# A hybrid attention block on eight cores: roundings and rests placed by queue models, and a first phase in a new order

## The chip, the cores and the metric

The kernel runs on the eight cores of one Trainium2 chip. Its time is the device time of the slowest core in microseconds, the median of several executions. Of one execution there is a profile, taken on that execution's slowest core.

## What is computed

The reference is one layer of a hybrid decoder block for 1024 tokens and 16 learned meta tokens, with a width of 1024:

```python
u = rmsnorm(h, norm_mix_g[layer])
proj = u @ w_in[layer]
qa, ka, va, qr, kr, vr, gr_out, g_a, g_r = jnp.split(proj, SPLIT_POINTS, axis=-1)
...
y_ret = head_rms(o_ret).reshape(B, L, RET_WIDTH) * jax.nn.silu(gr_out)
merged = (jax.nn.sigmoid(g_a) * (y_da @ w_proj_da[layer])
          + jax.nn.sigmoid(g_r) * (y_ret @ w_proj_ret[layer]))
h = h + merged @ w_out[layer]
u = rmsnorm(h, norm_mlp_g[layer])
h = h + jnp.square(jax.nn.relu(u @ w_up[layer])) @ w_down[layer]
```

`y_da` is a differential attention of 8 heads (two softmax maps a head, one subtracted from the other with a learned factor), `o_ret` a retention of 4 heads, a linear attention whose scores decay with distance. The output is normed once more and the meta tokens are dropped.

## The kernel before, in words

Each core computes 128 of the 1024 output tokens, its own tokens, and needs every token before them for keys and values. All inputs are fp32. A product is made of three passes in `fp32r`, a format with fewer bits of mantissa: a 128x1024 tile of weights, `w_raw`, is rounded by ScalarE to `w_hi` (line 945), VectorE subtracts that from it and gets the rest, `w_lo` (line 571), and TensorE multiplies high by high, low by high and high by low (`passes`, lines 583 to 585). The tokens are treated in the same way (`xt_hi`, `xt_lo`; own tokens `xo_hi`, `xo_lo`). Only the values of the attention, `daV`, are multiplied in one pass of plain fp32 (line 801).

The order of TensorE's work is the list `PLAN`, made by `make_plan`. Its steps are: `("K", h, q)`, a quarter of the keys of attention head h; `qr` and `qa`, eight rows each that give the retention's and the attention's queries of the own tokens; `stats`, the sums over each token's squares; `bcast`, the spreading of 1/rms of each token to all partitions (`rbc`); `qrT`, `t`, `tT` and `score`, by which the retention's scores come from the queries times the key weights (the keys themselves are never made); `gate`, four groups of eight rows for the three gates; `S` and `T`, a head's scores with its softmax and its transposes; `retU` and `retV`, sums of probabilities with tokens, and their products with the value weights, for eight blocks d of the width; `daU` and `daV`, the same for the attention; then the projections `wr` and `wd`, the output product `wo`, and the feed-forward part `up` and `down`. TensorE counts finished steps in the semaphore `pe_step`.

SyncE loads the tiles in the order of their use, each into a cell of SBUF behind the step that frees it. `place_tiles` computes for each tile a time at which it has landed, from the model times of the steps in `step_ns`, and from that the step of `PLAN` at which ScalarE rounds it and the step at which VectorE makes its rest. Both engines walk through `PLAN` in order:

```python
for i, step in enumerate(PLAN):
    while tile and low_at[tile] == i:
        low_part(dve, nc.vector, tile).then_inc(S["w_lo"], 1)
        tile = next(waiting, None)
```

So the tiles placed at a step stand in the engine's queue ahead of what the engine itself does for that step (its `pur_lo`, for example, the low part of `retU`'s result, which waits until TensorE has ended the step), and an engine works its queue off in order. In the version before, rounding and rest of a tile are mostly at one step, and the placement has fixed distances to the use (4.5 and 3.0 us in the model) and a list of step kinds to avoid; what the engine itself does isn't counted.

`norms` (line 1236) is VectorE's chain of small operations that turns the sums of squares into 1/rms and two diagonal matrices, `diag`, for `bcast`. `norm_keys` multiplies a head's keys by `rbc` into `kf`, and `low_keys` and its counterpart on ScalarE make `ks`, the keys' high and low parts. `norm_heads` sums the attention output's squares per head ahead of its projection.

## Time and profile before

| | |
|---|---|
| median of three executions | 599.09 us (596.51 to 599.95) |
| the profiled execution | 600.08 us |
| span of its slowest core, core 1 | 598.3 us |
| other cores' spans | 592.8 to 595.5 us |
| TensorE busy on core 1 | 549.1 us (92%) |
| VectorE, ScalarE busy | 394.3 us (66%), 321.0 us (54%) |
| mean granted clock of TensorE on core 1 | 0.953 |

The span reaches from a core's first instruction to its last; some 1.8 us of the execution's time lie outside. The granted clock is TensorE's, as a share of 2.4 GHz; it has two levels, 2.4 and 1.2 GHz, so 0.75 over a stretch says that it was at the lower one for half of it.

### The profile page before, as it was taken

How to read it: one execution, taken by the hardware profiler on the slowest of the kernel's cores; microseconds unless marked ns; L12 is line 12 of the kernel's file. 1: busy time of each engine (PE TensorE's matmuls, PEld its weight loads, DVE VectorE, ACT ScalarE, POOL GpSimd, SP SyncE). 2: the span in 40 equal slices, each digit the busy share in tenths (PEclk: the TensorE clock that was granted, in tenths of full speed). 3: DMA queues.
4: the chain of work that ended last, by engine and by line, in shares of the span. 5: the costliest groups of instructions: out<-in, count | busy, mean ns of one | idle time of the engine just before them, and what ended most of it. 6: DMA issues, size and time to landing. Idle time of an engine off the chain costs nothing.

```text
span 598.3 us, 7140 instructions; the slowest of 8 cores (592.8 to 598.3 us)
## 1 busy us (share of the span) xinstructions
PE 549.1 (92%) x2730; PEld 460.2 (77%) x2730; DVE 394.3 (66%) x521; ACT 321.0 (54%) x417; POOL 0.2 (0%) x4
## 2 busy tenths in 40 slices
PE   2997867998999999999779999999998989999994
PEld 1985646896689778977558888888887767888883
DVE  3988775036437657766789684722627988989893
ACT  4855577105243534463679875413416656867770
POOL 0000000000000000000000000000000000000000
PEclk9997889899599999999789999999999889999998
DMA  7998805005510221025596527384428999999930
GB/s 231 330 332 284 255 28 174 0 1 148 169 62 10 107 106 70 1 72 210 182 317 231 176 71 259 111 320 156 138 73 263 323 345 317 326 342 323 333 135 35
DMA packets 30386, 110.18 MB, mean 184 GB/s; under 512 B 3504, under 2 KB 3760, under 8 KB 30224
## 3 DMA queue, kind: packets, MB, share of 16 engines
q1 hardware_dynamic: 30352, 109.72, 55.1%
q8 instruction: 22, 0.36, 0.2%
q14 instruction: 12, 0.10, 0.1%
HBM read 109.19 MB, written 0.52 MB: 183 GB/s over the span
## 4 chain that ended last, share of the span: by engine, by line
PE 78%; DVE 12%; issue 4%; ACT 3%; DMA 2%; SPq 0%; DVEq 0%; ACTq 0%
PE psum L583 22%; PE psum L584 22%; PE psum L585 22%; DVE w_lo L571 4%; PE psum L699 3%; PE psum L698 3%; PE psum L801 2%; PE psum L607 2%; DMA xt_raw<-in_xt 2%; PE psum L705 1%; DVE ks L1202 1%; ACT w_hi L945 1%; PE psum L723 1%; DVE z L1283 1%; PE psum L719 0%
## 5 line engine op out<-in xcount | busy, mean ns | idle before, releaser
L571 DVE TENSOR_TENSOR w_lo<-w_raw,w_hi 128x1024 fp32r<-128x1024 f32 x176 | 209.1, 1221 | 49.0 <-ACT w_hi L945 46.5
L945 ACT ACTIVATE w_hi<-w_raw 128x1024 fp32r<-128x1024 f32 x176 | 179.9, 1054 | 86.4 <-PE psum L585 75.7
L583 PE MATMUL psum<-xt_hi,w_hi 128*128 128x348 f32 x192 | 63.4, 330 | 11.9 <-DVE xt_lo L1210 11.8
L584 PE MATMUL psum<-xt_lo,w_hi 128*128 128x348 f32 x192 | 62.5, 326 | 0.0
L585 PE MATMUL psum<-xt_hi,w_lo 128*128 128x348 f32 x192 | 62.4, 325 | 0.0
L583 PE MATMUL psum<-w_hi,xo_hi 128*128 128x512 f32 x96 | 44.3, 462 | 9.0 <-DVE w_lo L571 7.8
L583 PEld LDWEIGHTS psum<-xt_hi,w_hi 128*128 128x128 f32 x192 | 36.9, 192 | 13.3 <-issue 12.6
L1283 DVE CUSTOM_DVE_ANT_0 z<-psum,bias 128x1044 f32<-128x1044 f32 x16 | 19.9, 1245 | 35.2 <-PE psum L699 35.2
L584 PE MATMUL psum<-w_lo,xo_hi 128*128 128x512 f32 x96 | 41.9, 436 | 0.0
L585 PE MATMUL psum<-w_hi,xo_lo 128*128 128x512 f32 x96 | 41.6, 433 | 0.0
L1010 ACT ACTIVATE z<-z,few 128x1044 f32<-128x1044 f32 x16 | 18.7, 1168 | 38.2 <-DVE few L1288 38.2
L584 PEld LDWEIGHTS psum<-xt_lo,w_hi 128*128 128x128 f32 x192 | 36.8, 192 | 0.1
L585 PEld LDWEIGHTS psum<-xt_hi,w_lo 128*128 128x128 f32 x192 | 36.7, 191 | 0.0
L945 ACT ACTIVATE a_raw<-psum,few 128x96 f32<-128x96 f32 (+3 forms) x40 | 10.3, 348 | 44.2 <-PE psum L705 44.2
L583 PEld LDWEIGHTS psum<-w_hi,xo_hi 128*128 128x128 f32 x96 | 20.4, 212 | 16.8 <-DVE w_lo L571 9.5
L945 ACT ACTIVATE pud<-psum,vecs 128x512 f32<-128x512 f32 x8 | 5.5, 689 | 49.8 <-PE psum L723 49.8
L583 PE MATMUL psum<-a_hi,x_hi 128*128 128x512 f32 (+2 forms) x88 | 31.7, 360 | 0.0
L584 PE MATMUL psum<-a_lo,x_hi 128*128 128x512 f32 (+2 forms) x88 | 31.1, 354 | 0.0
L585 PE MATMUL psum<-a_hi,x_lo 128*128 128x512 f32 (+2 forms) x88 | 31.1, 354 | 0.0
L1386 DVE TENSOR_SCALAR pud<-psum,vecs 128x512 f32<-128x512 f32 x8 | 6.0, 750 | 34.5 <-PE psum L723 34.5
L583 PE MATMUL psum<-w_hi,uT_hi 128*128 128x512 f32 x64 | 25.5, 398 | 0.9 <-issue 0.7
L583 PE MATMUL psum<-t_hi,xt_hi 128*128 128x256 f32 (+4 forms) x72 | 24.2, 335 | 2.1 <-DVE t_lo L1202 2.1
(205 smaller groups left out, 1136.1 us busy)
## 6 DMA issues: line engine op xcount, KB each, us to landing
w_raw<-in_w SPq DMA_DIRECT2D x184, 512.0 KB, 11.0
xt_raw<-in_xt SPq DMA_DIRECT2D x8, 522.0 KB, 12.3
x_raw<-in_w SPq DMA_DIRECT2D x8, 512.0 KB, 6.4
decay<-in_decay SPq DMA_DIRECT2D x1, 1504.0 KB, 8.2
bias<-in_dist SPq DMA_DIRECT2D x1, 522.0 KB, 3.5
xo_raw<-in_xo SPq DMA_DIRECT2D x1, 512.0 KB, 17.6
x_res<-in_x_own SPq DMA_DIRECT2D x1, 512.0 KB, 15.1
g_fin<-in_g_fin SPq DMA_DIRECT2D x1, 512.0 KB, 5.9
```

The costliest lines, as they stand in the source:

```text
L571: return engine.tensor_tensor(lo[:, :], raw[:, 0:lo.shape[-1]], hi[:, :].bitcast(F32), ALU.subtract)
L583: nc.tensor.matmul(out, st_hi, mv_hi, start=first, stop=False)
L584: nc.tensor.matmul(out, st_hi, mv_lo, start=False, stop=False)
L585: return nc.tensor.matmul(out, st_lo, mv_hi, start=False, stop=last)
L607: mm = nc.tensor.transpose(psum[:, bank, n * P:(n + 1) * P], src, ident[:, :])
L698: nc.tensor.matmul(out, q_hi[:, c, h, :], ks[h % 2][c][:, part], start=True, stop=False)
L699: mm = nc.tensor.matmul(out, q_lo[mine, h, :], ks[h % 2][c][mine, part], start=False, stop=True)
L801: mm = nc.tensor.matmul(psum[:, 4 + h // 4, (h % 4) * P:(h % 4 + 1) * P], pud[d % 2][:, h, :], w_raw[tile][:, h * P:(h + 1) * P], start=d ...
L945: return nc.scalar.activation(dst, src, func, scale=scale)
L1010: nc.scalar.activation(z[:, c, 0:LQ], z[:, c, 0:LQ], ACT.Exp, bias=nb[:, c:c + 1], scale=DA_SCALE, accum_out=esum[:, c:c + 1]).then_inc(S[ ...
L1283: nc.vector.tensor_tensor_reduce(z[:, c, 0:LQ].rearrange("p (n k) -> p n k", n=3), psum[:, SCORE_BANKS[0]:SCORE_BANKS[0] + 3, 0:PART], bia ...
L1386: nc.vector.tensor_scalar(da_to(pud[d % 2], 1), da_from(da_pair(d)[1]), g_mix[:, d:d + 1], None, ALU.mult).then_inc(S["pud_dve"], 1)
```

## The change

The order of TensorE's steps up to the first attention head is written anew. All eight rows `qr` come before `stats`, head 1's last quarter of keys behind `stats`, all rows `qa` before `bcast`. Rows 0 to 5 of the first gate group are multiplied in one pass of plain fp32, without rounding and rest, and stand behind `bcast`, behind `qrT` and around the last `tT`. The own tokens' squares are summed by ScalarE, in one operation that also accumulates, from a second copy of the own tokens (`xq`, 0.5 MB more to load); VectorE's 2.0 us reduction goes. Both heads' first keys are normed at `bcast`, into buffers of their own, and rounded during the retention's scores. `place_tiles` now carries a model of ScalarE's and of VectorE's queue (`Queue`), with the engines' own work per step, and gives rounding and rest each its own step. The cells are laid out anew.

```diff
-    plan = [("K", h, q) for q in range(4) for h in range(2)]
-    plan += [("qr", k) for k in range(6)] + [("stats",), ("qr", 6), ("qr", 7), ("bcast",)]
-    plan += [("qa", k) for k in range(3)] + [("qrT",)] + [("qa", k) for k in range(3, KT)]
+    gate = [("gate", g, k) for g in range(4) for k in range(KT)]
+    plan = [("K", h, q) for q in range(4) for h in range(2)][:-1]
+    plan += [("qr", k) for k in range(KT)] + [("stats",), ("K", 1, 3)]
+    plan += [("qa", k) for k in range(KT)] + [("bcast",)] + gate[:2] + [("qrT",)] + gate[2:4]
     plan += [("t", 0, 0), ("t", 0, 1), ("t", 1, 0), ("t", 1, 1), ("tT", 0)]
-    plan += [("t", 2, 0), ("t", 2, 1), ("tT", 1), ("t", 3, 0), ("t", 3, 1), ("tT", 2)]
-    gate = [("gate", g, k) for g in range(4) for k in range(KT)]
-    plan += gate[:1] + [("tT", 3)]
-    plan += [("score", n) for n in range(9)]
-    plan += [("qaT",)] + gate[1:5]
-    gate = gate[5:]
+    plan += [("t", 2, 0), ("t", 2, 1), ("tT", 1), ("t", 3, 0), ("t", 3, 1), ("tT", 2), gate[4], ("tT", 3), gate[5]]
+    plan += [("score", n) for n in range(9)] + [gate[6]]
+    plan.insert(plan.index(("score", 2)), ("qaT",))
+    gate = gate[7:]
     for h in range(6):
         plan += [("S", h, 0), gate[0], ("S", h, 1)]
-        if h == 0:
-            plan += gate[1:3]
-            gate = gate[2:]
         plan += [("K", h + 2, q) for q in range(4)] + [("T", h), gate[1]]
         gate = gate[2:]
     plan += [("S", 6, 0), gate[0], ("S", 6, 1)] + gate[1:5] + [("T", 6), gate[5]]
...
-    return tile[0] == "daV"
+    return tile[0] == "daV" or tile[:2] == ("gate", 0) and tile[2] < 6
...
+    if kind == "gate" and is_plain(s):
+        return 1850
...
+class Queue:
+
+    def __init__(self, work, first, begin):
+        self.own = []
+        for i, s in enumerate(PLAN):
+            if s in first:
+                self.own.append((BEGIN[i], first[s], i))
+            if work(s):
+                after, ns = work(s)
+                self.own.append((BEGIN[i + 1] + after, ns, i))
+        self.now, self.last = begin, -1
+
+    def put(self, earliest, ns, latest, least, most):
+
+        while True:
+            release, own_ns, step = self.own[0] if self.own else (math.inf, 0, len(PLAN))
+            start = max(self.now, earliest)
+            waits = max(self.now, release) + own_ns
+            if step >= most or step >= least and (start + ns <= release + OVER_NS or waits > latest and start < waits):
+                break
+            self.now, self.last = waits, step
+            self.own.pop(0)
+        self.now = start + ns
+        under_way = int(np.searchsorted(BEGIN, start, side="right")) - 1
+        return start, max(min(under_way, step, most), self.last + 1, least)
 
 
 def place_tiles(cells):
@@ -198,9 +268,10 @@
...
-            low_at[tile] += 1
-    return raw_cell, hi_cell, behind, hi_behind, first, at, low_at
+            least = hi_behind[tile] + 1
+        start, step = scalar.put(wish, SCALAR_NS, due[tile] - 3000, least, most)
+        split_at[tile] = step, start
+        start, step = vector.put(start + SCALAR_NS + HAND_NS, VECTOR_NS, due[tile] - 1400, step, most)
+        low_at[tile] = step, start
+        assert tile[0] == "x" or step <= FIRST_USE[tile], (tile, PLAN[step], start, use, split_at[tile], vector.last)
+    return raw_cell, hi_cell, behind, hi_behind, first, split_at, low_at
...
+            def gate_row(g, k):
+
+                freed = (("gate_out", 2 * g + 1 - 2) if g else ("rbc", 1),) if k == 0 else ()
+                tile = ("gate", g, k)
+                if not is_plain(tile):
+                    return rows(OWN_BANKS, xo_hi[:, k, :], xo_lo[:, k, :], tile, k == 0, k == KT - 1, freed)
+                pe.wait_ge(raw_in[sem_of[tile]], 16 * turn_of[tile])
+                for half in range(2):
+                    for name, count in freed:
+                        pe.wait_ge(S[name], count + half)
+                    mm = nc.tensor.matmul(psum[:, OWN_BANKS[half], :], xo_gain[:, k, :], w_raw[tile][:, halves[half]],
+                                          start=k == 0, stop=k == KT - 1)
                 return mm
 
             def last_rows(banks, hi, lo, kind, *half):
@@ -631,21 +738,21 @@
...
                     high_part(tile)
                     tile = next(waiting, None)
-                if step == ("qr", 0):
-                    copy(xo_raw[:, :, :], xo_raw[:, :, :], func=ACT.Square).then_inc(S["xo_sq"], 1)
-                if step == ("qa", 3):
+                if step == ("qr", 4):
+                    act.wait_ge(S["xq_in"], 16)
+                    nc.scalar.activation(xq[:, :], xq[:, :], ACT.Square, accum_out=sums[:, own:own + 1])\
+                        .then_inc(S["own_sq"], 1)
+                if step == ("score", 6):
                     act.wait_ge(S["lam"], 1)
                     nc.scalar.activation(lam[:, 2:4], lam[:, 0:2], ACT.Exp).then_inc(S["lam_e"], 1)
...
-                    dve.wait_ge(S["xo_sq"], 1)
-                    nc.vector.tensor_reduce(xo_sum[:, :], xo_raw[:, :, :].rearrange("p k n -> p n k"), AX_X, ALU.add)\
-                        .then_inc(S["xo_sum"], 1)
-                if step == ("qa", 1):
-                    low_keys(0)
-                    norm_keys(1)
-                if step == ("qa", 3):
+                if step in (("score", 3), ("score", 5)):
+                    low_keys(step[1] // 2 - 1)
+                if step == ("score", 6):
                     lambdas()
```

What this does to an engine's queue is seen in its own order, as the program leaves it.

VectorE from the last diagonal of `norms` on, before: three rests of attention query rows (`w_lo_249` to `w_lo_251`), then head 0's keys, three more rests, and the keys' low parts.

```order
L1249 TENSOR_TENSOR diag_662<-ident,rstd_r 16x16
L1251 TENSOR_TENSOR diag_662<-ident,rstd_r 128x1024
L571 TENSOR_TENSOR w_lo_249<-w_raw_65,w_hi_425 128x1024
L571 TENSOR_TENSOR w_lo_250<-w_raw_66,w_hi_426 128x1024
L571 TENSOR_TENSOR w_lo_251<-w_raw_67,w_hi_427 128x1024
L1265 TENSOR_TENSOR kf<-psum,rbc 128x1044
L571 TENSOR_TENSOR w_lo_252<-w_raw_68,w_hi_428 128x1024
L571 TENSOR_TENSOR w_lo_253<-w_raw_69,w_hi_429 128x1024
L571 TENSOR_TENSOR w_lo_254<-w_raw_70,w_hi_430 128x1024
L1202 TENSOR_TENSOR ks_657<-kf,ks_657 64x1044
L1202 TENSOR_TENSOR ks_658<-kf,ks_658 64x1044
L1265 TENSOR_TENSOR kf<-psum,rbc 128x1044
```

After the change, at the same place (`diag_650` is the last diagonal):

```order
L1351 TENSOR_TENSOR diag_650<-ident,rstd_r 16x16
L1353 TENSOR_TENSOR diag_650<-ident,rstd_r 128x1024
L662 TENSOR_TENSOR w_lo_253<-w_raw_69,w_hi_423 128x1024
L662 TENSOR_TENSOR w_lo_254<-w_raw_70,w_hi_424 128x1024
L662 TENSOR_TENSOR w_lo_255<-w_raw_71,w_hi_425 128x1024
L662 TENSOR_TENSOR w_lo_256<-w_raw_72,w_hi_426 128x1024
L1367 TENSOR_TENSOR kf_652<-psum,rbc 128x1044
L1367 TENSOR_TENSOR kf_653<-psum,rbc 128x1044
L662 TENSOR_TENSOR w_lo_257<-w_raw_77,w_hi_427 128x1024
L1303 TENSOR_TENSOR qrT_lo<-psum,qrT_hi 128x512 x2
L662 TENSOR_TENSOR w_lo_258<-w_raw_78,w_hi_428 128x1024
L662 TENSOR_TENSOR w_lo_259<-w_raw_79,w_hi_429 128x1024
```

The rests behind the norm are those of rows 4 to 7 of the attention's queries (`w_raw_69` to `w_raw_72`), both heads' keys `kf` follow at once, and the low parts `ks` are gone from here; `w_raw_77` is the first tile of `t`, since the gate tiles 73 to 76 have no rest.

VectorE in the retention stage, before. `w_raw_121` and `w_raw_122` are the tiles of `retV` 1, `w_raw_123` and `w_raw_124` those of `retV` 2, the two that follow those of `retV` 3, in both versions; the first `pur_lo` here is that of `retU` 2 and the second that of `retU` 3.

```order
L571 TENSOR_TENSOR w_lo_305<-w_raw_121,w_hi_481 128x1024
L571 TENSOR_TENSOR w_lo_306<-w_raw_122,w_hi_482 128x1024
L1202 TENSOR_TENSOR a_lo<-a_raw,a_hi 128x1024
L1210 SCALAR_TENSOR_TENSOR pur_lo_651<-psum,vecs,pur_hi_649 128x512
L571 TENSOR_TENSOR x_lo_615<-x_raw_614,x_hi_613 128x896
L571 TENSOR_TENSOR w_lo_307<-w_raw_123,w_hi_483 128x1024
L571 TENSOR_TENSOR w_lo_308<-w_raw_124,w_hi_484 128x1024
L1202 TENSOR_TENSOR a_lo<-a_raw,a_hi 128x896
L1210 SCALAR_TENSOR_TENSOR pur_lo_650<-psum,vecs,pur_hi_648 128x512
L571 TENSOR_TENSOR x_lo_620<-x_raw_619,x_hi_618 128x896
L571 TENSOR_TENSOR w_lo_309<-w_raw_125,w_hi_485 128x1024
```

After the change, from `retU` 2's `pur_lo` to the rest behind `retU` 3's:

```order
L1311 SCALAR_TENSOR_TENSOR pur_lo_638<-psum,vecs,pur_hi_636 128x512
L662 TENSOR_TENSOR w_lo_299<-w_raw_121,w_hi_469 128x1024
L662 TENSOR_TENSOR w_lo_300<-w_raw_122,w_hi_470 128x1024
L662 TENSOR_TENSOR x_lo_598<-x_raw_597,x_hi_596 128x896
L1303 TENSOR_TENSOR a_lo<-a_raw,a_hi 128x768
L1311 SCALAR_TENSOR_TENSOR pur_lo_639<-psum,vecs,pur_hi_637 128x512
L662 TENSOR_TENSOR w_lo_301<-w_raw_123,w_hi_471 128x1024
L662 TENSOR_TENSOR w_lo_302<-w_raw_124,w_hi_472 128x1024
L662 TENSOR_TENSOR x_lo_603<-x_raw_602,x_hi_601 128x896
L662 TENSOR_TENSOR w_lo_303<-w_raw_125,w_hi_473 128x1024
L1303 TENSOR_TENSOR a_lo<-a_raw,a_hi 128x768
```

The rests of `retV` 1 (`w_lo_299`, `w_lo_300`) stood ahead of `retU` 2's `pur_lo` and now stand behind it, and those of `retV` 2 (`w_lo_301`, `w_lo_302`) stand behind `retU` 3's. TensorE's order here is `retU` 2, `retV` 1, `retU` 3, `retV` 2 in both.

TensorE around the broadcast, before: the broadcast, three rows of attention queries (of which the first is shown), later eight transposes of the retention's queries:

```order
L647 MATMUL psum<-diag_661,ones_r 128x512 x2
L649 MATMUL psum<-diag_661,ones_r 128x16
L647 MATMUL psum<-diag_662,ones_r 128x512 x2
L649 MATMUL psum<-diag_662,ones_r 128x16
L583 MATMUL psum<-w_hi_425,xo_hi 128x512
L584 MATMUL psum<-w_lo_249,xo_hi 128x512
L585 MATMUL psum<-w_hi_425,xo_lo 128x512
L583 MATMUL psum<-w_hi_425,xo_hi 128x512
L584 MATMUL psum<-w_lo_249,xo_hi 128x512
L585 MATMUL psum<-w_hi_425,xo_lo 128x512
```

After the change:

```order
L753 MATMUL psum<-diag_649,ones_r 128x512
L753 MATMUL psum<-diag_650,ones_r 128x512
L756 MATMUL psum<-diag_649,ones_r 128x16
L756 MATMUL psum<-diag_650,ones_r 128x16
L698 MATMUL psum<-w_raw_73,xo_gain 128x512 x2
L698 MATMUL psum<-w_raw_74,xo_gain 128x512 x2
L714 MATMUL psum<-ident,qr_st 128x128 x8
L698 MATMUL psum<-w_raw_75,xo_gain 128x512 x2
L698 MATMUL psum<-w_raw_76,xo_gain 128x512 x2
L674 MATMUL psum<-w_hi_427,qrT_hi 128x512
L675 MATMUL psum<-w_lo_257,qrT_hi 128x512
L676 MATMUL psum<-w_hi_427,qrT_lo 128x512
```

Four plain rows (`w_raw_73` to `w_raw_76` times `xo_gain`, line 698) stand around the transposes (line 714), each two matmuls of 512 columns; then the three-pass rows of `t` begin.

## Rows read from the trace of the kernel before

**Rows 1.** Stages of core 1: from:to, engines' busy us, granted clock, DMA share

```profile
45.70:103.50 57.80, 43.53 (x181) 33.08 (x181) 42.41 (x63) 36.37 (x50) 0.00 (x0) 0.85 0.59 183
103.50:148.70 45.20, 43.31 (x248) 39.01 (x248) 14.67 (x20) 10.91 (x15) 0.00 (x0) 0.96 0.17 51
148.70:174.60 25.90, 25.86 (x103) 20.70 (x104) 11.07 (x16) 7.18 (x10) 0.00 (x0) 0.74 0.33 106
...
273.30:315.60 42.30, 36.10 (x136) 25.45 (x135) 31.07 (x47) 28.10 (x42) 0.00 (x0) 0.88 0.77 259
315.60:369.40 53.80, 53.06 (x293) 47.05 (x291) 40.50 (x46) 40.85 (x52) 0.00 (x0) 1.00 0.48 167
...
453.70:504.60 50.90, 44.97 (x189) 34.76 (x188) 44.19 (x63) 32.05 (x40) 0.00 (x0) 0.93 1.00 326
```

**Rows 2.** Span and clock of cores

```profile
core 1: 598.3 us, clock 0.953
...
die 1 (median of its cores): 593.8 us, clock 0.968
```

**Rows 3.** What TensorE waited for: total us, times, longest

```profile
PE psum L583 <- DVE w_lo L571: 13.0, 7, 3.0
...
PE psum L607 <- DVE o_da L1315: 1.9, 1, 1.9
```

**Rows 4.** Timeline before the first query row: start us, us, engine, operation

```profile
32.90 1.24 DVE L1221 TENSOR_TENSOR xt_raw<-xt_raw 128x1044 f32<-128x1044 f32 x1
...
34.24 0.32 PE L583 MATMUL psum<-xt_hi,w_hi 128*128 128x348 f32 x1
```

**Rows 5.** Timeline of the norm and the broadcast

```profile
48.08 0.17 DVE L1238 COPY few<-psum 128x10 f32<-128x10 f32 x1
...
54.00 3.48 DVE L571 TENSOR_TENSOR w_lo<-w_raw,w_hi 128x1024 fp32r<-128x1024 f32 x3
...
56.82 0.80 PE L583 MATMUL psum<-w_hi,xo_hi 128*128 128x512 f32 x1 [1.17 <-ACT rbc L945]
```

**Rows 6.** Two attention value tiles in fp32, TensorE; below them their loads

```profile
449.99 3.73 PE L801 MATMUL psum<-w_raw,pud 128*128 128x128 f32 x32
453.47 0.48 PE L583 MATMUL psum<-w_hi,yrT_hi 128*128 128x512 f32 x1
...
454.02 0.39 PE L585 MATMUL psum<-w_hi,yrT_lo 128*128 128x512 f32 x1
454.25 0.39 PE L583 MATMUL psum<-w_hi,yrT_hi 128*128 128x512 f32 x1
...
L801 PEld LDWEIGHTS psum<-w_raw,pud x128: 187/192/192, 384.8 to 453.3; 128*128 128x128 f32 x128
```

**Rows 7.** Timeline of retention sums 2 and 3: TensorE, ScalarE, VectorE

```profile
327.00 0.40 PE L583 MATMUL psum<-p_hi,x_hi 128*128 128x512 f32 x1
...
330.85 0.40 PE L583 MATMUL psum<-w_hi,pur_hi 128*128 128x512 f32 x1
...
326.34 2.00 ACT L945 ACTIVATE w_hi<-w_raw 128x1024 fp32r<-128x1024 f32 x2
...
331.05 0.69 ACT L945 ACTIVATE pur_hi<-psum,vecs 128x512 fp32r<-128x512 f32 x1 [1.88 <-PE psum L723]
...
334.92 1.28 ACT L945 ACT_TABLE_LOAD   x1
...
341.34 0.83 ACT L945 ACTIVATE a_hi<-a_raw 128x768 fp32r<-128x768 f32 x1
...
342.20 0.96 DVE L1202 TENSOR_TENSOR a_lo<-a_raw,a_hi 128x768 fp32r<-128x768 f32 x1 [5.74 <-ACT a_hi L945]
343.07 0.74 DVE L1210 SCALAR_TENSOR_TENSOR pur_lo<-psum,vecs,pur_hi 128x512 fp32r<-128x512 f32 x1
```

**Rows 8.** VectorE behind the attention's values

```profile
456.69 1.23 DVE L571 TENSOR_TENSOR w_lo<-w_raw,w_hi 128x1024 fp32r<-128x1024 f32 x1 [1.65 <-ACT w_hi L945]
457.84 1.40 DVE L1309 TENSOR_REDUCE few<-sq_da 128x4 f32<-128x512 f32 x2
```

## What the change does to the time: the prediction

> **What bounds the kernel now.** I began with the table of stages [rows 1]: for each stage its length, TensorE's busy time and the granted clock. TensorE is the bound: between the scores and the values of the retention (315.6 to 369.4) it is busy 53.06 of 53.80 us at full clock. What can be won is where it isn't so. From the first query row's end to the last retention score, 45.7 to 103.5, it is busy 43.53 of 57.80 us: 14.3 us of waits. The next stage waits 1.9 us (45.20 less 43.31), the stage of head 0's scores and rows not at all, but its clock is 0.74. The last two heads wait 6.2 us, and the stage of the outputs' projections 5.9 us. A granted clock below 1.00 is time at 1.2 instead of 2.4 GHz, and a share c of a stage of length L costs (1-c)L: 0.15 x 57.8 = 8.7, 0.04 x 45.2 = 1.8, 0.26 x 25.9 = 6.7 us. In the first of these stages every us of waiting goes with 8.7/14.3 = 0.61 us of clock. I use this 0.61 wherever waits come or go; it is an estimate from one stage.
>
> The list of TensorE's waits [rows 3] then says for what: 13.0 us in seven waits for a tile's rest (VectorE's `w_lo`), all behind ScalarE's or VectorE's other work, not behind a transfer. The list of cores [rows 2] shows that the profiled core 1 is the longest, 598.3 us, and its neighbours' median is 593.8.
>
> **The first phase.** The change takes six of the first gate group's eight rows out of the chain of roundings and rests, moves keys behind the sums, and puts the rounding of heads 0's and 1's keys into the retention scores, where VectorE and ScalarE are idle (both under 15 of 45.2 us busy [rows 1]). VectorE's sum of the own tokens' squares goes too. In the stages up to 174.6 I count all waits as gone and then put back what I can derive: gone are 14.3 + 1.9 = 16.2 us of waits and 8.7 + 1.8 + 6.7 = 17.2 us of clock, 33.4 in all.
>
> Put back, first: head 1's last keys no longer stand ahead of the first query row. TensorE is ready for it at 34.24, when those keys began [rows 4]; VectorE has squares to add until 32.90 + 1.24 = 34.14 and then needs 1.16 for the tile's rest (3.48 for three [rows 5]), to 35.3: a wait of 1.1. Second: `norms` stands in VectorE's queue behind the rests of query rows 2 and 3 of the attention, and those wait for ScalarE, which first copies out the retention's queries. With the sums ended at 48.3 the norms begin at about 50.5; from the first copy to the first rest behind them is 54.00 - 48.08 = 5.9 us [rows 5], so row 4's rest ends at 57.6, and TensorE wants it at 56.6 (48.3, then keys for 2.9 and four rows of 1.38): 1.0 to 1.1. Third, the row behind the broadcast still waits for `rbc` to be copied, 1.17 before [rows 5]; I take 1.3. In all 3.5 us, with 0.61 x 3.5 = 2.1 of clock.
>
> Fourth, the price of a plain fp32 row. The profile has no gate row of this kind, but it has the values of the attention: two tiles, 32 records of 128 columns, from 449.99 to 453.47 [rows 6], 1.74 us a tile with the same 1024 columns. A three-pass row is six matmuls that start 0.23 apart, 1.38 [rows 6]. So a plain row costs 0.36 more, six of them 2.2 us. Bounds: nothing, and 0.42 a row (by 3.73, the time that the same 32 show with the last one's tail), 2.5. Their weights are fp32, 187 to 192 ns a load [rows 6]; since 32 matmuls with a load each go through in 3.48 us, 0.109 apiece, the loads lie under the matmuls, and a gate row has four records, not sixteen. I put nothing for them.
>
> The Trainium skill, "TensorE: Matmul & The Clock Gate", section "Weight-path perf modes — Fast Weight Load (FWL) and DoubleRow", says that the fast load is on only where the input isn't fp32. This rule speaks against plain rows; were their loads exposed, four of 0.192 a row would make 4.6 us more, where the row shows none.
>
> Together 3.5 + 2.1 + 2.2 = 7.8 put back: the first phase gains 33.4 - 7.8 = **25.6**. The 0.5 MB more that are loaded for the squares, and ScalarE's square with its sum, cost nothing as long as `norms` waits for the queue ahead of it; without that cover the square is one more ScalarE operation of about 1.1.
>
> **The retention stage.** Here I expect the change to lose. Now the tiles of the values are rounded and their rests made well ahead: 315.6 to 369.4 has no wait for them. In the changed order (the piece on VectorE's queue) the rests of `retV` 1 and of `retV` 2 stand behind `pur_lo` of `retU` 2 and 3. But that `pur_lo` reads what `retU` has just ended, and TensorE goes from `retU` 2 straight to `retV` 1, so it now waits for all of ScalarE's `pur_hi` (0.69), `pur_lo` (0.74) and a rest (1.16) [rows 5, 7]: 2.6 us. At `retU` 3 it is worse. Count from `retU` 2's end: TensorE waits 2.6, multiplies the values 2.8 (twelve at 0.23), sums 3.85 (327.00 to 330.85 [rows 7]) and wants the next at 9.2. ScalarE does `pur_hi` 0.7 and four roundings, 3.7, then the gates with two table loads, 334.92 to 341.34, 6.4 [rows 7]: 10.8; then `a_hi` 0.83, after which VectorE has `a_lo` 0.87 (start to start), `pur_lo` 0.74 and the rest 1.16: 14.4. A wait of 5.2. Behind it `retV` 3's second tile comes 1.2 late, since ScalarE is still behind. In all 9.0 us of waits, and 5.5 of clock at 0.61: **+14.5**. The bounds: nothing, if the queue is ahead anyway, and the clock at half much longer, both rivals below.
>
> **The rest.** Behind the attention's values VectorE now idles 1.65 us for a rounding, makes a rest (456.69), and only then sums the heads' squares (457.84) [rows 8]. The changed queue has that rest elsewhere, so the norm begins some 2.1 us earlier, which covers the 1.9 us for which TensorE waits there (`o_da` [rows 3]): -1.9, and -1.2 of clock, **-3.1**. The last two heads and the feed-forward part keep their kinds of waits, 6.2 us in the former; I find as many in the new order and put nothing, with 2 us to either side. Loads: the DMA share is 0.59 or less in the stages up to 174.6 and 0.77 in the last two heads' [rows 1], so I expect tiles to land before their use and put nothing; a late one is in the second rival.
>
> **The sum.** 598.3 - 25.6 + 14.5 - 3.1 = 584.1 for core 1. The others begin from 593.8 [rows 2] and do not have all of the clock loss that core 1 has at head 0; by the difference of the spans (598.3 - 593.8) I take 4.5 us of the gain off for them: 593.8 - 21.1 + 14.5 - 3.1 = 584.1. Both the same, so the slowest of eight is a little above: +1.5, as the next core after core 1 stood 1.7 above the median. 585.6, and 1.8 outside the span (600.08 - 598.3) gives 587.4 for a run like the profiled one. That one stood 1.0 above the median of the three, 599.09; so **586.4**, 12.7 faster.
>
> **Rivals.**
> *No new waits in the retention stage* (0.17). For it: TensorE is the bound there, and a rest of 1.16 hides easily if VectorE gets to it once. Against: in an in-order queue the place decides, and it is behind `pur_lo`. It would give 586.4 - 14.5 = 571.9.
> *The first phase gives less* (0.11): with head 1's keys away, every query row needs its rest at once, and VectorE, busy 42.41 of 57.80 us there, becomes the bound from the first row on; or a tile comes late behind the transfers in front of it. Half of its waits stay and half of their clock: about 8 us less gain, 594.
> *Slower than before* (0.04): the waits at `retU` 2 and 3 put the clock to 1.2 GHz and, coming again each 7 us, hold it there until the retention's end. 45 us of work at half clock cost 22 more than the forecast's 5.5, about 17: 603.9. It decides from some 13 us more than forecast. For it: at head 0 the clock was at 0.74 over 25.9 us without a single wait, after one wait of 1.9 [rows 1]. Against: the stage of 14.3 us of waits still had 0.85.
> The Trainium skill, "TensorE: Matmul & The Clock Gate", section "HAM oscillation — how this bites in real kernels", tells of a kernel that lost its clock anew at each wait; by it this rival's mechanism would hold at each `retU`.
> *My forecast*: 0.68.
>
> **Range and chances.** Changes of under 0.5%, 3 us, can't be told from none. The range takes in the first rival below (571) and the second above, with 3 us for the other sizes: 571 to 597, about 8 in 10 with what may be wrong in the sizes. The forecast's own is 580 to 593. Faster by over 0.5%: 0.93, same 0.04, slower 0.03.
>
> **What would show it.** In the changed profile: seven waits for `w_lo` shrink to two or three of about 1 us before the scores; six gate rows of 1.7 us each; the first scores of head 0 about 26 us earlier; two new waits of 2.6 and 5.2 us on `w_lo` behind `retU` 2 and 3, with a clock below 1.00 in that stage; no wait for `o_da`. I am wrong if TensorE goes through `retU` 2 and 3 without a wait, if the clock stays low after head 0, or if the gate rows take over 2 us.

## The result: 1.3% faster

| | before | changed kernel |
|---|---|---|
| median, six executions each | 599.64 us | 593.09 us |
| the profiled execution | 600.08 us | 590.05 us |
| spans of the cores in it | 592.8 to 598.3 us | 580.1 to 588.2 us |
| ratio of the times | | 0.987 (0.984 to 0.991) |

Two of the six executions of the changed kernel had cores at a lower granted clock and stay out of the ratio; "undisturbed" below are the cores of a die that all had a mean clock above 0.95. The other four gave 590.05 to 593.91 us, a middle of 592.1. So the change is worth 7.5 us where 12.7 were forecast; the time lies inside the stated range.

The profile after is that of core 6, the slowest. Its list of cores (span, mean granted clock):

```profile
core 0: 580.5 us, clock 0.982
core 1: 587.1 us, clock 0.967
...
core 6: 588.2 us, clock 0.967
core 7: 580.1 us, clock 0.976
...
die 1 (median of its cores): 585.5 us, clock 0.968
```

The typical core is at 583.7 (die 0) or 585.5 us, where [rows 2] had 593.8. But the cores lie further apart, 8.1 us against 5.5, and the slowest of them sets the time.

The table of stages of core 6 (length, busy us by engine, granted clock, DMA share and GB/s), to be read against [rows 1]: the first two lines are the first phase from the first query row to head 0's end, then the last two heads, the retention's sums and values, and the outputs' projections:

```profile
34.70:132.30 97.60, 92.82 (x482) 75.92 (x481) 58.77 (x84) 47.47 (x65) 0.00 (x0) 1.00 0.53 172
132.30:149.40 17.10, 17.10 (x91) 14.64 (x90) 8.82 (x14) 6.63 (x9) 0.00 (x0) 1.00 0.31 119
...
250.70:293.50 42.80, 39.16 (x137) 27.46 (x135) 30.67 (x46) 27.62 (x41) 0.00 (x0) 0.80 0.67 216
293.50:358.50 65.00, 57.43 (x291) 49.34 (x289) 39.88 (x44) 39.59 (x49) 0.00 (x0) 0.92 0.50 168
444.00:488.10 44.10, 36.49 (x159) 28.38 (x158) 30.42 (x48) 27.55 (x33) 0.00 (x0) 0.96 0.99 324
```

From 34.7 to 149.4 TensorE is busy 109.92 of 114.7 us, and the clock is 1.00 throughout; before, waits and clock cost 33 us there. The stage of retention sums and values was the best one, 53.06 of 53.80 us busy at a clock of 1.00; now it loses the most, with 57.43 of 65.00 us busy at 0.92. What TensorE waited for in all (total us, times, longest):

```profile
PE psum L674 <- DVE w_lo L662: 9.6, 5, 3.3
PE psum L714 <- DVE merged L1511: 2.8, 1, 2.8
PE psum L674 <- DVE mT_lo L1303: 2.3, 1, 2.3
PE psum L714 <- DVE h_own L1521: 1.9, 1, 1.9
```

The 13.0 us in seven waits of [rows 3] are 9.6 in five, and only two of them, 2.0 us together, lie in the first phase. The wait for `o_da` is gone, but waits for `merged` and `h_own` have come up, which the list of before does not have; the one for `mT_lo` was there before (2.8).

Over all cores it reads so. I cut each core's list of matmuls at the same steps; per stage the median of the cores' lengths and, in brackets, the us in which TensorE had no matmul, and the us lost to the clock (half of the time at 1.2 GHz). The third and fourth columns belong to experiments below.

| stage | before | changed | all edits | old placing |
|---|---|---|---|---|
| first keys to head 0's end | 159.3 (16.8; 10.2) | 137.7 (5.0; 0) | 137.1 (6.2; 0) | 143.5 (8.2; 3.4) |
| heads 1 to 5 | 98.8 (0; 0) | 99.8 (0.8; 0) | 99.7 (0.8; 0) | 102.3 (1.8; 1.7) |
| heads 6 and 7 | 41.2 (6.2; 3.4) | 42.2 (4.1; 7.7) | 39.6 (4.1; 5.1) | 42.9 (9.2; 3.6) |
| retention sums, values | 53.6 (0.8; 0) | 64.7 (7.6; 4.3) | 55.0 (1.6; 0) | 54.0 (0; 1.5) |
| attention sums, values | 84.5 (0; 0) | 85.2 (0.2; 0) | 85.1 (0.1; 0) | 84.6 (0; 0) |
| projections to the first `up` | 43.9 (5.7; 3.4) | 42.9 (6.6; 1.7) | 44.2 (7.3; 3.4) | 42.4 (7.2; 0) |
| feed-forward | 92.5 | 92.1 | 92.0 | 92.4 |

The change wins 21.6 us in the first stage and gives back 11.1 in the fourth. Heads 1 to 5 are 1.0 us longer, of which 0.8 is one wait at 192.34 on core 6 for which the profile names no engine; its cause stays open.

**The first phase, close by.** TensorE's timeline of core 6 (start us, us, operation, the wait before it and its releaser):

```profile
35.64 0.47 PE L674 MATMUL psum<-w_hi,xo_hi 128*128 128x512 f32 x1 [0.90 <-DVE w_lo L662]
...
58.49 0.50 PE L674 MATMUL psum<-w_hi,xo_hi 128*128 128x512 f32 x1 [1.14 <-DVE w_lo L662]
...
65.14 1.21 PE L753 MATMUL psum<-diag,ones_r 128*128 128x512 f32 x4 [0.87 <-ACT qa_st L1045]
...
67.44 3.67 PE L698 MATMUL psum<-w_raw,xo_gain 128*128 128x512 f32 x8 [0.78 <-ACT rbc L1045]
70.95 1.04 PE L714 MATMUL psum<-ident,qr_st 128*128 128x128 f32 x8
```

There is a wait of 0.90 for the first query row's rest and one of 1.14 for row 4's behind the norm. The next, 0.87 ahead of the broadcast, is for ScalarE's copy of the attention's queries (`qa_st`), and 0.78 behind it are for `rbc`. Two plain gate rows lie between 67.44 and 70.95. Later there are 0.74 and 0.36 for `t_lo`.

**The retention stage, close by.** TensorE, then ScalarE, then VectorE, around `retU` 2 and 3:

```profile
310.73 0.76 PE L674 MATMUL psum<-w_hi,pur_hi 128*128 128x512 f32 x1 [2.85 <-DVE w_lo L662]
...
322.36 0.76 PE L674 MATMUL psum<-w_hi,pur_hi 128*128 128x512 f32 x1 [3.35 <-DVE w_lo L662]
...
307.91 0.69 ACT L1045 ACTIVATE pur_hi<-psum,vecs 128x512 fp32r<-128x512 f32 x1 [1.37 <-PE psum L830]
...
309.34 1.99 ACT L1045 ACTIVATE w_hi<-w_raw 128x1024 fp32r<-128x1024 f32 x2
...
312.19 1.28 ACT L1045 ACT_TABLE_LOAD   x1
...
316.79 1.91 ACT L1045 ACTIVATE gate_out<-gate_out 128x2048 f32<-128x2048 f32 x1
318.61 0.82 ACT L1045 ACTIVATE a_hi<-a_raw 128x768 fp32r<-128x768 f32 x1
...
309.37 2.35 DVE L662 TENSOR_TENSOR w_lo<-w_raw,w_hi 128x1024 fp32r<-128x1024 f32 x2
...
319.46 0.96 DVE L1303 TENSOR_TENSOR a_lo<-a_raw,a_hi 128x768 fp32r<-128x768 f32 x1 [6.74 <-ACT a_hi L1045]
320.34 0.74 DVE L1311 SCALAR_TENSOR_TENSOR pur_lo<-psum,vecs,pur_hi 128x512 fp32r<-128x512 f32 x1
321.00 2.35 DVE L662 TENSOR_TENSOR w_lo<-w_raw,w_hi 128x1024 fp32r<-128x1024 f32 x2
```

`retU` 2 ends at 307.88. `pur_hi` comes at 307.91, `pur_lo` at 308.70, and only behind it the rests of `retV` 1 (309.37): TensorE has waited 2.85. At `retU` 3 the gate functions, from 312.19 to 318.6, hold up `a_hi`, that holds up `a_lo` and `pur_lo` on VectorE (idle for 6.74 us), and behind these stand the rests of `retV` 2: 3.35 us.

**The end.** VectorE, and below it SyncE's queue of transfers (start of the first and time until the last is issued):

```profile
468.72 4.62 DVE L662 TENSOR_TENSOR w_lo<-w_raw,w_hi 128x1024 fp32r<-128x1024 f32 x4
473.26 0.68 DVE L1509 TENSOR_TENSOR merged<-psum,gate_a 128x512 f32<-128x512 f32 x1
...
484.15 0.69 DVE L1521 TENSOR_TENSOR h_own<-psum,x_res 128x512 f32<-128x512 f32 x1 [4.61 <-DMA x_res<-in_x_own]
...
430.29 35.19 SPq L605 DMA_DIRECT2D w_raw<-in_w  x26
465.52 1.18 SPq L620 DMA_DIRECT2D x_res<-in_x_own  x1
```

VectorE waited for `x_res`, the own tokens for the residual sum: their transfer was issued at 465.52, behind 26 tiles. And `merged` at 473.26 stood behind four rests, 4.62 us.

### The profile page after: what moved, and what is told of

It reads as the page before. It is cut to its first block, busy times and chain, and to the rows that moved or that the text cites. A ratio compares the mean times of both kernels' runs of the same rounds, so it can differ in the third digit from the quotient of the medians.

```text
span 588.2 us, 7094 instructions; the slowest of 8 cores (580.1 to 588.2 us)
## 1 busy us (share of the span) xinstructions
PE 543.1 (92%) x2716; PEld 453.1 (77%) x2716; DVE 383.8 (65%) x514; ACT 316.1 (54%) x412; POOL 0.2 (0%) x4
## 4 chain that ended last, share of the span: by engine, by line
PE 75%; DVE 8%; DMA 8%; ACT 6%; issue 3%; SPq 0%; DVEq 0%; ACTq 0%
PE psum L674 21%; PE psum L675 20%; PE psum L676 20%; DMA x_res<-in_x_own 3%; PE psum L806 3%; DVE w_lo L662 3%; DMA w_raw<-in_w 3%; PE psum L805 3%; PE psum L714 2%; PE psum L908 2%; DMA xt_raw<-in_xt 2%; PE psum L698 1%; PE psum L812 1%; ACT w_hi L1045 1%; DVE xt_raw L1322 1%
## 5 line engine op out<-in xcount | busy, mean ns | idle before, releaser
L662 DVE TENSOR_TENSOR w_lo<-w_raw,w_hi 128x1024 fp32r<-128x1024 f32 x170 | 199.1, 1220 | 47.7 <-ACT w_hi L1045 47.1
L1045 ACT ACTIVATE w_hi<-w_raw 128x1024 fp32r<-128x1024 f32 x170 | 174.2, 1057 | 71.2 <-DMA w_raw<-in_w 42.0
L674 PE MATMUL psum<-w_hi,xo_hi 128*128 128x512 f32 x84 | 37.8, 451 | 2.0 <-DVE w_lo L662 2.0
L676 PE MATMUL psum<-w_hi,xo_lo 128*128 128x512 f32 x84 | 35.6, 423 | 0.0
L675 PE MATMUL psum<-w_lo,xo_hi 128*128 128x512 f32 x84 | 35.5, 422 | 0.0
L674 PE MATMUL psum<-w_hi,fT_hi 128*128 128x512 f32 x64 | 25.2, 394 | 0.0
L675 PE MATMUL psum<-w_lo,uT_hi 128*128 128x512 f32 x64 | 25.1, 392 | 0.0
L675 PE MATMUL psum<-w_lo,fT_hi 128*128 128x512 f32 x64 | 25.0, 391 | 0.0
L676 PE MATMUL psum<-w_hi,fT_lo 128*128 128x512 f32 x64 | 25.0, 391 | 0.0
```

The source lines that it names most:

```text
L662: return engine.tensor_tensor(lo[:, :], raw[:, 0:lo.shape[-1]], hi[:, :].bitcast(F32), ALU.subtract)
L674: nc.tensor.matmul(out, st_hi, mv_hi, start=first, stop=False)
L675: nc.tensor.matmul(out, st_hi, mv_lo, start=False, stop=False)
L676: return nc.tensor.matmul(out, st_lo, mv_hi, start=False, stop=last)
L1045: return nc.scalar.activation(dst, src, func, scale=scale)
```

## The experiments

Each was run beside the kernel before on the same chip; the chips differed in the clock that they granted. Lengths are read from cores at full clock where the run has such, otherwise only the waits are.

**Rests ahead.** The first theory, the place in VectorE's queue:

```diff
+    for d in (1, 2, 3):
+        for tile in (("retV", d, 0), ("retV", d, 1)):
+            step, start = low_at[tile]
+            low_at[tile] = min(step, STEP["retU", d + 1]), start
```

> The changed kernel with one edit: the rests of the value tiles of retV 1, 2 and 3 are placed at the step of retU 2, 3 and 4, so they stand ahead of that step's pur_lo in VectorE's queue. Theory A (the place in the in-order queue makes the three new waits): the waits of 2.9, 3.4 and 1.4 us behind retU 2, 3 and 4 go, with the 4.3 us of clock that the median core lost in that stage; the stage of retention sums and values falls from 64.7 to about 54 us and the kernel by 9 to 11 us, ratio to before about 0.970. Rival B (ScalarE's queue of roundings and gate functions, or the transfers, set the pace and VectorE's order only shows it): waits of 3 us or more stay at retU 3, the kernel gains under 4 us, ratio 0.982 or more. Rival C (the feed-forward end is bound by transfers that began earlier): the stage gets shorter, but what is won comes back as waits behind the attention's values, ratio 0.98 or more.

The three waits for `w_lo` are gone, and another of 4.8 us has come, ahead of `retU` 4; the stage has 60.5 us (idle 4.8, clock 3.4), with 64.7 before the edit. Core 4: TensorE's waits, then VectorE:

```profile
PE psum L678 <- DVE x_lo L666: 4.8, 1, 4.8
...
306.63 2.35 DVE L666 TENSOR_TENSOR w_lo<-w_raw,w_hi 128x1024 fp32r<-128x1024 f32 x2
...
312.93 2.35 DVE L666 TENSOR_TENSOR w_lo<-w_raw,w_hi 128x1024 fp32r<-128x1024 f32 x2
...
322.90 0.75 DVE L1315 SCALAR_TENSOR_TENSOR pur_lo<-psum,vecs,pur_hi 128x512 fp32r<-128x512 f32 x1
323.57 1.08 DVE L666 TENSOR_TENSOR x_lo<-x_raw,x_hi 128x896 fp32r<-128x896 f32 x1
```

The rests of `retV` 1 begin at 306.63 and those of `retV` 2 at 312.93; both pairs are done before TensorE takes them, at 310.27 and 317.02. But `x_lo` 4 now is what stands behind `pur_lo` 3, and that waits for ScalarE's gate functions. Between the theories: the order made the three waits, and behind them lay a second cause, ScalarE's, at nearly the same place. Undisturbed cores: 579.5 us against 585.0, so 5.5 of the 9 to 11 us that theory A gave.

**Gate functions later.** The second cause alone:

```diff
-                if step == ("retU", 3):
+                if step == ("retU", 6):
                     act.wait_ge(S["gate_out"], 8)
```

> The changed kernel with one edit: ScalarE's sigmoids and silu of the gates, 6.4 us with two table loads, stand at retU 6 instead of retU 3. Theory A (order on VectorE): the wait behind retU 2 stays at 2.9, and the one behind retU 3 only falls from 3.4 to pur_hi + pur_lo + rest = 0.7 + 0.7 + 1.2 = 2.6 to 2.9, the one behind retU 4 stays or becomes 2.9; the kernel moves by less than 1 us, or loses up to 3 where a wait comes up at retU 6. Rival B (the gates on ScalarE are the cause): the wait behind retU 3 goes altogether and the kernel gains 3 us or more.

```profile
PE psum L674 <- DVE w_lo L662: 9.1, 5, 2.9
...
PE psum L674 <- DVE pur_lo L1311: 1.1, 1, 1.1
```

Gaps of core 0, read off the same timeline: 2.85 behind `retU` 2, 2.85 behind `retU` 3, 1.37 behind `retU` 4, and a new one of 1.1 for `pur_lo` where the gates stand now. The stage has 66.3 us. So the gates were worth just 0.5 to 0.7 us of the wait at `retU` 3 (3.35 on core 6 and 3.52 on core 0 with them) as long as the order stayed. Ratio 0.995 (0.989 to 1.002). This ratio, like those of the old placing and of the three passes, is from executions in which most cores had a mean clock of about 0.92, of both kernels; it can't be set against the changed kernel's 0.987.

**Both causes.** The rests ahead, and ScalarE's gate functions in two parts:

```diff
                     for branch in (gate_a, gate_r):
                         copy(branch[:, :], branch[:, :], func=ACT.Sigmoid)
+                if step == ("retU", 4):
                     copy(gate_out[:, :, :], gate_out[:, :, :], func=ACT.Silu).then_inc(S["sig"], 1)
```

> The kernel with the rests ahead (first run), and besides ScalarE's gate functions in two parts: the sigmoids stay at retU 3, the silu stands at retU 4, so each part fits into ScalarE's idle time of 4 to 7 us there. Theory A (two causes in one place: VectorE's order, and 6.4 us of gate functions ahead of the pur_hi on which VectorE's pur_lo and x_lo 4 hang): the wait of 4.8 us that was left ahead of retU 4 goes to under 1, the stage of retention sums and values falls from 60.5 to 53 to 55 us, with its clock at 1.00 or nearly, and the undisturbed cores come to 572 to 575 us. Rival B (the tokens' rest is late for another reason, its transfer or the number of roundings): 3 us or more stay.

ScalarE of core 6, the gate functions with `a_hi` and `pur_hi` now between them:

```profile
314.59 1.28 ACT L1049 ACT_TABLE_LOAD   x1
...
316.85 1.04 ACT L1049 ACTIVATE gate_r<-gate_r 128x1024 f32<-128x1024 f32 x1
317.79 0.83 ACT L1049 ACTIVATE a_hi<-a_raw 128x768 fp32r<-128x768 f32 x1
...
320.17 1.28 ACT L1049 ACT_TABLE_LOAD   x1
321.46 1.92 ACT L1049 ACTIVATE gate_out<-gate_out 128x2048 f32<-128x2048 f32 x1
```

The wait ahead of `retU` 4 is 0.6, the stage's idle time 0.7 us (it was 7.6), its length 55.4 with 2.2 us lost to the clock, which this chip granted lower. Its median time was 593.66 us beside 615.31 of the kernel before on the same chip, 0.965, without an interval, since both had the lower clock. The wait went as theory A says; its time for undisturbed cores could not be read, as there were none.

**Old placing.** The new steps, cells and plain rows, with the placement rule and constants of the kernel before:

```diff
+        landed = int(np.searchsorted(BEGIN, queue + LATENCY_NS + (X_SLACK_NS if tile[0] == "x" else 0)))
+        at[tile] = max(min(landed, latest), begun + 1)
...
-        start, step = scalar.put(wish, SCALAR_NS, due[tile] - 3000, least, most)
-        split_at[tile] = step, start
```

> The new order of steps, plain rows, cells and keys of the changed kernel, but rounding and rest of every tile placed by the rule of the kernel before, with its constants and without the queue models. Theory A (the first phase was won by the order of steps and the plain rows, and the queue models brought the retention stage's waits): the retention stage falls back to about 54 us, the first phase loses a few us of its 21.7 at most, the kernel gets faster than the changed one, ratio about 0.972 to 0.982. Rival B (the queue models are what took the waits out of the first phase): waits for w_lo of 8 us or more come back before head 0, ratio 0.99 or more.

TensorE's waits of core 0:

```profile
PE psum L810 <- DVE z L1398: 9.1, 2, 7.2
PE psum L672 <- DVE w_lo L660: 6.0, 2, 4.2
...
PE psum L712 <- DVE o_da L1415: 1.9, 1, 1.9
```

The last column of the table (four cores at full clock) is the answer, and it lies between the theories: the retention stage is whole again, 54.0 us, and the first phase keeps 15.8 of its 21.6 us. So the queue models were worth 5.8 us there, 2.5 in heads 1 to 5 and 0.7 in the last two heads (there is one wait of 7.2 us for `z`), and they cost 10.7 in one stage. Ratio 0.990 (0.985 to 0.995); the undisturbed cores, four of another execution, had 582.0 us, the changed kernel's 585.0. What of the 15.8 us belongs to the order of the steps, to the squares on ScalarE, to the later rounding of the keys or to the new cells is not separated by any run.

**Three passes.** The plain rows taken back:

```diff
-    return tile[0] == "daV" or tile[:2] == ("gate", 0) and tile[2] < 6
+    return tile[0] == "daV"
```

> The changed kernel with one edit: the six plain gate rows are again three passes with rounding and rest. By the rows of the trace six rows save 6 x 0.37 = 2.2 us on TensorE. Theory A (VectorE has idle time from the broadcast's copies on, 6.1 us before the keys are normed, so most of the six rests fit): waits in the first phase grow by 1 to 4 us, net between -2 and +2 us against the changed kernel, ratio 0.984 to 0.991. Rival B (the plain rows are what frees VectorE's queue, and without them its rests are late at every row): waits of 6 us or more come back in the first phase, with clock, ratio 1.00 or more.

On the two cores at full clock the first stage is 137.2 us with 5.4 of waits, against 137.7 with 5.0 (138.4 in a later run). The rest of it, TensorE's work, falls by 0.9 us and the waits grow by 0.4. So VectorE's queue had the time, as theory A says, and the plain rows bought nothing here; the kernel with all edits, below, has three passes too and 1.3 us less in this stage than the changed kernel on the same chip. Ratio 0.992 (0.988 to 0.997).

**Keys ahead,** twice:

```diff
-    plan = [("K", h, q) for q in range(4) for h in range(2)][:-1]
-    plan += [("qr", k) for k in range(KT)] + [("stats",), ("K", 1, 3)]
+    plan = [("K", h, q) for q in range(4) for h in range(2)]
+    plan += [("qr", k) for k in range(KT)] + [("stats",)]
```

> The changed kernel with one edit: head 1's last quarter of keys is back ahead of the first query row and no longer behind the sums. Theory A (those keys are cover for the norm's chain, 5.9 us of VectorE, ahead of the rest of query row 4): the first wait of 0.9 goes, and the one in the attention's query rows grows from 1.1 to about 4, the first phase is longer by 2 to 3 us, more with the clock. Rival B (the place of the keys doesn't matter, since the rests of rows 4 to 7 find their time anyway): the first phase stays within 1 us.

> The changed kernel with head 1's last quarter of keys ahead of the first query row, once more, because the first run of it fell on a chip whose low clock in the first phase hid the waits there. Theory A (the keys behind the sums cover the norm's chain): the wait in the attention's query rows is about 4 us instead of 1.1, and from the keys' begin to the first score of head 0 there are 2 to 3 us more than the changed kernel's 120.9 to 121.3. Rival B: within 1 us.

Both runs fell on chips that granted 0.81 of the clock over long stretches of the first phase (22.3 to 54.2 us on core 4 of the first run). TensorE comes late there, and the wait in the attention's query rows is 1.2 us at most, and absent on five of eight cores, in both runs; other kernels on the same two chips have at most 0.7. The stage from the first keys to head 0's end had 140.9 and 144.7 us, that of other kernels on the first chip 141.0 to 142.2, on the second (with three passes) 142.3. What the keys cover at full clock is not settled.

**Norm later.** The `o_da` wait brought back:

```diff
-                if step == ("wr", 9):
+                if step == ("ydT", 0):
                     norm_heads()
```

> The changed kernel with one edit: norm_heads stands directly ahead of the first ydT, behind one more rest of VectorE (that of wd 4), as in the kernel before, so the wait of TensorE for o_da should come back with 2 to 3 us. Theory A (from the last daU on the transfers are what the time is made of, since every tile's rounding waits for its landing): the waits behind it (the one for the second half of wd, merged, h_own; 7 us together) shrink by as much, and the stretch from the last value to the end keeps its 135 us within 1. Rival B (the waits there have causes of their own on the engines): the stretch gets longer by 2 to 3 us.

The wait did not come; TensorE was at 0.81 of the clock there, and arrived late. So the run tells nothing of what follows such a wait: 43.9 us for the projections beside 43.7 and 42.8 of others on the same chip.

**Half the bytes** of `wd` and `wo`. ScalarE rounds the loaded half twice and VectorE takes the rest as zero, so the product of these is not the reference's:

```diff
-                sp.dma_start(w_raw[tile][:, :], t["w"][TILE[tile]]).then_inc(raw_in[sem_of[tile]], 16)
+                cols = slice(0, D // 2 if tile[0] in ("wd", "wo") else D)
+                sp.dma_start(w_raw[tile][:, cols], t["w"][TILE[tile]][:, cols]).then_inc(raw_in[sem_of[tile]], 16)
...
```

> The changed kernel, but of the sixteen tiles of wd and wo only the left half is loaded (4 MB less of 110); the engines do as much work as ever, with the left half twice and its rest taken as zero. Theory A (transfers bound the end): of the 7 us of waits behind the attention's values less than 3 stay, and the stretch from the last value to the end falls from 135.2 to 129 to 132. Rival B (the waits are made by the engines' queues): the stretch moves by less than 1 us.

On the same chip as the last, in one execution, the projections' stage has 41.3 us instead of 43.9, the idle time 3.5 instead of 4.9. The waits for `h_own` (0.5 to 2.9 us on six cores in the run before, on three in the first run with the keys ahead) and for `mT_lo` (0.5 to 1.25 on three) are gone on all eight cores, and the one for `merged` is 2.8 on all of them (2.4 to 2.8 before). So the waits at the end have two kinds: those that go with the bytes, and `merged`, which is VectorE's queue. The gain of 2.6 us lies between theory B's 1 and theory A's 3.

**All edits.** Rests ahead, split gates, three passes, and the rests of `wo` 5 to 7 behind `merged`; beside it the changed kernel as it is, on the same chip.

```diff
+    for tile in (("wo", 5), ("wo", 6), ("wo", 7)):
+        low_at[tile] = STEP["wo", 0], low_at[tile][1]
```

> The kernel with rests ahead and split gate functions, and besides: the six gate rows in three passes again (in the run of that edit alone the undisturbed cores had 96.0 and 96.9 us for the first phase's main stage where the changed kernel has 98.2), and the rests of wo 5, 6 and 7 behind the `merged` of wd half 1 and no longer ahead of it. Theory A: the stage of retention sums and values has 54 to 55 us where the changed kernel has 64.7, the first phase is 1 to 2 us shorter, and the wait for merged falls from 2.8 to about 1.4 (its two operations). Undisturbed cores come to 571 to 574 us, 12 to 14 under the changed kernel; ratio to before 0.962 to 0.968. Rival B (the end is bound by transfers alone): the merged wait only moves to the next tile, and the kernel is 2 us less good, ratio about 0.970.

> The changed kernel as it is, on the same chip as the kernel with all edits, so that the two are compared directly. By the first measurement its ratio to before is 0.987, the stage of retention sums and values has 64 to 65 us with waits of 2.9, 3.4 and 1.4, and on undisturbed cores the span is 580 to 588 us. A chip that grants a lower clock in the first phase hides its first two waits of 0.9 and 1.1.

Ratio to the kernel before **0.970 (0.967 to 0.973)**; undisturbed executions gave 579.03 to 581.48 us, the changed kernel's 590.85, the kernel before's 597.30 to 601.44. Median cores: 573.5, 584.7, 594.2. Core 0, first phase and retention stage, two waits, and VectorE at the end:

```profile
34.50:131.30 96.80, 91.22 (x493) 77.84 (x493) 65.38 (x90) 53.63 (x71) 0.00 (x0) 1.00 0.52 173
289.00:344.00 55.00, 53.43 (x295) 46.44 (x294) 40.20 (x45) 41.12 (x51) 0.00 (x0) 1.00 0.60 192
...
PE psum L720 <- DVE h_own L1528: 5.4, 1, 5.4
...
PE psum L680 <- DVE x_lo L668: 1.6, 1, 1.6
...
469.68 0.69 DVE L1528 TENSOR_TENSOR h_own<-psum,x_res 128x512 f32<-128x512 f32 x1 [6.17 <-DMA x_res<-in_x_own]
```

The stage of sums and values has 55.0 us at a clock of 1.00. In the last one theory B is right: the wait for `merged` went, and `h_own` waited 5.4 us instead, since VectorE was idle 6.17 us for `x_res`.

**Own tokens earlier.** Beside the edits of the last kernel, only the place of one transfer in SyncE's queue (and the step at which its buffer is given up by a tile) is changed:

```diff
-                      (("wd half", 0), load_own), (("down", 2 * KT), load_gain)]
+                      (("wr", 2 * KT - 1), load_own), (("down", 2 * KT), load_gain)]
```

> The kernel with all edits so far, and the core's own tokens for the residual sum (x_res) are loaded behind wr 15, ahead of five tiles of up, and no longer behind wd half 0. In the run before, VectorE waited 6.2 us for them and TensorE 5.4 us for h_own behind it. Theory A (that wait is the place of one transfer in a full queue): it goes to under 1 us, and since the up tiles have time to spare (no wait in the stretch of the feed-forward part) the stretch from the last value to the end falls from 135.7 to about 131; the undisturbed cores come to 569 us, ratio to before about 0.962. Rival B (the end is bound by the sum of the bytes): the wait moves to the first up tiles, the stretch stays at 135 to 136.

```profile
471.01 0.69 DVE L1528 TENSOR_TENSOR h_own<-psum,x_res 128x512 f32<-128x512 f32 x1 [1.63 <-PE psum L682]
```

VectorE (core 0) now waits for TensorE there. The projections' stage is 39.3 us with 0.2 of waits, and was 42.2 to 44.2 with 3.1 to 7.3 in every other kernel that loads all its bytes; the second run with the keys ahead, on the same chip, has 4.0 us of waits in it. Nor did a wait move to the `up` tiles, as theory B says: the feed-forward part has none on any of the eight cores, and just ahead of it there is at most 1.1 us (core 1). The lengths that the expectation gives can't be compared at this clock. Times on this chip, of low clock for all: 598.60 us beside 622.65 before, 0.961, the best ratio of all, again without an interval.

## Why the prediction was right, and where not

**First phase: the mechanism right, the sum helped by luck.** Forecast waits 1.1, 1.0 to 1.1 and 1.3, measured 0.90, 1.14 and, for `rbc`, 0.78. The 0.87 for `qa_st` and the 1.1 for `t_lo` were not in the sum; all waits of the stage make 5.0 us on the typical core and not 3.5. Against them stand the 2.1 us of clock that I put back and that didn't come: core 6 kept 1.00 throughout, and only three of the eight cores lost anything, 1.7 us each. Two plain rows took 3.51 us, 1.755 each, the forecast 1.74. (The upper bound of that price is worked out wrongly: 3.73 halved less 1.38 is 0.49 a row and not 0.42; nothing rests on it.) For the typical core the sum was 21.1 and 21.6 were measured, for core 1 25.6 and 162.8 - 139.3 = 23.5. The Trainium skill, "TensorE: Matmul & The Clock Gate", section "Weight-path perf modes — Fast Weight Load (FWL) and DoubleRow", gives plain fp32 no fast load; the trace doesn't contradict that, but shows, as [rows 6] did, that it costs nothing here: the gate rows' matmuls start 0.43 us apart with loads of 0.19 under them. What the rows didn't tell is that the plain rows were not needed; the run with three passes did.

**Retention stage: the mechanism right, the size off.** It was foretold at the right three places: 2.6, 5.2 and 1.2 us, measured 2.85, 3.35 and 1.37. The moment was right too: I had the rests of `retV` 2 ready 14.4 us after `retU` 2's end, and it was 322.36 - 307.88 = 14.5. The term that was mis-sized is the sum of waits and clock, +14.5 for +11.1. The moment is fixed by the chain of ScalarE and VectorE. So what TensorE itself loses to the clock between the two waits (1.7 us; it arrived at 319.02, 11.1 after and not 9.2) is taken out of the second wait, not added to it. And ScalarE's gate functions, in my sum a part of the second wait, were a cause of their own: with the order mended alone, 4.8 us of waiting stayed.

**Heads 6 and 7: the step "I put nothing" failed by 1.0 us.** The waits fell from 6.2 to 4.1, the clock's loss rose from 3.4 to 7.7. My 0.61 us of clock for one of waiting doesn't carry from stage to stage: it was 0 in the first phase after, 0.57 in the retention stage and 1.9 here. Nor are the kinds of waits kept: before, they were mostly for `w_lo`, now on core 6 they are 1.74 us for `a_raw` and 1.88 for `few`. Why the clock loses more there stays open.

**Behind the values: the step "-3.1" failed.** The norm did begin earlier and the `o_da` wait went, as I said; yet the whole stage moved by 1.0 us, as TensorE waits for `h_own` and `merged` there now. The words "a late one is in the second rival" were too cheap: in a queue with a DMA share of 0.99, once the wait for `merged` was gone, the place of one 0.5 MB transfer decided up to 4.9 us (44.2 to 39.3). The run with the own tokens earlier shows it for `h_own`; for `merged` the all-edits run does.

**The slowest of eight: the largest miss.** The forecast for the typical core was 584.1, and all undisturbed cores' median is 585.0: 0.9 off. For the slowest I added 1.5, and it is 592.1 - 1.8 - 585.0 = 5.3. With the 1.0 that I took off for the profiled run this makes the 5.7 us between 586.4 and 592.1. And the 0.9 is in part luck: the retention stage's 3.4 us less loss cancel the 2.1 us less gain behind the values and the 1.0 each in heads 1 to 5 and in heads 6 and 7. In the profiled execution the cores differ in the last two heads' stage (clock losses of 1.7 to 8.5 us) and in the projections (waits of 4.6 to 7.6); the slowest core was core 6 in it, core 7 in the three others of the ratio, and core 4 in the undisturbed one of the later run. What makes the cores differ stays open. I had read the high core 1 of before as an accident of its own; it was what the slowest of eight looks like.

The rivals: none of them came. The clock did not stay low through the retention stage (0.92). The section "HAM oscillation — how this bites in real kernels" of the Trainium skill's "TensorE: Matmul & The Clock Gate" has a kernel that loses the clock anew at every wait. The trace agrees for the two longer waits: core 6 was at half clock from 310.5 to 313.9 and from 320.8 to 327.6. But full clock came back between them, and the third wait, of 1.37, cost none. So the loss is 5.1 us on core 6 and 4.3 on the typical core, and not this rival's 22.

## What to carry over

When work is placed in an in-order queue, look at each entry that depends on the step just ended: whatever stands behind it is ready only one whole chain later, and a planner whose model puts such an entry behind that reading makes TensorE wait wherever the next step needs it at once. Where two engines' chains meet, a wait has the later one as its cause, and taking it away shows the next; both have to go. With the DMA queue full, as it was here behind the values, the order of the transfers can decide what is waited for, and one that is needed early is to be put ahead of those that have time.

## What wasn't expected of the hardware

Some chips granted 0.81 of the clock over long stretches, a third value beside the two levels named above: 157 us of core 0's span and 296 us of core 6's in the run with the own tokens earlier. The feed-forward part was then 100.4 us instead of 92, and the waits of the query rows ahead of the broadcast had shrunk, the one for row 4 to 0.5 to 0.7 us, because TensorE came later. An experiment on a wait of 1 us needs a chip at full clock.
